# Starting the SBUF tensors that TensorE streams at multiples of 2048 bytes

## The edit

The six 16,384-byte tensors and everything behind them are placed by hand, from the first multiple of 2048 bytes behind the small tensors. In the mixer's list of places xrp, whose size isn't a multiple of 2048 bytes (2 tiles of 515 elements, 4128 bytes with rounding), moves from the head to a place behind the tensors of whole tiles. No instruction, shape, order or wait is changed; addresses alone are.

```diff
-        x = sb("x", [P, KT * SEQ])
-        h_hi = sb("h_hi", [P, KT * SEQ], F32R)
-        h_lo = sb("h_lo", [P, KT * SEQ], F32R)
-        raw = sb("raw", [P, 2 * SLOT])
-        w_hi = sb("w_hi", [P, 2 * SLOT], F32R)
-        w_lo = sb("w_lo", [P, 2 * SLOT], F32R)
         rstd = sb("rstd", [P, SEQ])
...
         spare = sb("spare", [P, 3])
 
 
-        base = -(-nc.sbuf_base // 32) * 32
+        TILE_BYTES = SEQ * 4
+        tiles_at = -(-nc.sbuf_base // TILE_BYTES) * TILE_BYTES
 
         def region(name, shape, dt, at):
             return nc.alloc_sbuf_tensor_at(name, shape, dt, offset=at)
 
         KB2 = SEQ * 4
+        x, h_hi, h_lo, raw, w_hi, w_lo = (region(name, [P, KT * SEQ], dt, tiles_at + n * KT * KB2) for n, (name, dt) in enumerate((
+            ("x", F32), ("h_hi", F32R), ("h_lo", F32R), ("raw", F32), ("w_hi", F32R), ("w_lo", F32R))))
+        assert 2 * SLOT == KT * SEQ
+        base = tiles_at + 6 * KT * KB2
         act_at = base
...
         places = {}
-        for name, size in (("xrp", 2 * XP * 4), ("gt", 4 * KB2), ("xc", 4 * KB2), ("ra", 4 * KB2), ("ib", 4 * KB2),
+        for name, size in (("gt", 4 * KB2), ("xc", 4 * KB2), ("ra", 4 * KB2), ("ib", 4 * KB2),
                            ("th", 4 * KB2), ("qn", 4 * KB2), ("kn", 4 * KB2), ("v", 4 * KB2), ("qT", 4 * KB2),
-                           ("kT", 4 * KB2), ("a", 2 * KB2), ("aT", 2 * KB2), ("bd", 2 * KB2), ("mask", (P + 64) * 4),
+                           ("kT", 4 * KB2), ("a", 2 * KB2), ("aT", 2 * KB2), ("bd", 2 * KB2), ("xrp", 2 * XP * 4), ("mask", (P + 64) * 4),
                            ("st", 128 * 4)):
```

## What the kernel has to compute

```python
def swiglu_ffn(h, w_in, w_out):
    gu = h @ w_in
    g, u = jnp.split(gu, 2, axis=-1)
    return (jax.nn.silu(g) * u) @ w_out
...
        x = x + 0.5 * swiglu_ffn(rms_norm(x, ffn1_norm[l]), ffn1_w_in[l], ffn1_w_out[l])
        h = rms_norm(x, mix_norm[l])
        proj = h @ w_in_proj[l]
...
        y_attn = diff_attention(q, k, v, cos, sin, q_norm[l], k_norm[l], lam,
                                subln_norm[l], lambda_init)
        y_rnn = rg_lru_branch(xr, gate, conv_w[l], conv_b[l], rg_w_a[l], rg_b_a[l],
                              rg_w_x[l], rg_b_x[l], rg_a_param[l])
        x = x + jnp.concatenate([y_attn, y_rnn], axis=-1) @ w_out_proj[l]
        x = x + 0.5 * swiglu_ffn(rms_norm(x, ffn2_norm[l]), ffn2_w_in[l], ffn2_w_out[l])
```

## Where the time went without the edit

| what | value |
|---|---|
| time, median of 3 runs | 942.45 us |
| span of the profiled execution | 940.4 us |
| TensorE matmul busy | 925.7 us (98%), 4154 records |
| TensorE weight load busy | 754.3 us (80%) |
| VectorE busy | 482.5 us (51%) |
| ScalarE busy | 331.2 us (35%) |
| DMA, mean busy share of queue q1 | 26.9% |
| granted TensorE clock in four stretches of the two FFNs | 1.00 |

### One profiled run, no edit

How to read it: one execution, slowest core, us unless ns; L and a number is a source line. 1 busy time by engine, 2 the same in 40 slices (tenths; PEclk the granted TensorE clock), 3 DMA queues, 4 the chain that set the end, 5 groups by cost and what they waited for, 6 DMA issues and landing times.

```text
span 940.4 us, 11101 instructions
## 1 busy us (share of the span) xinstructions
PE 925.7 (98%) x4154; PEld 754.3 (80%) x4154; DVE 482.5 (51%) x712; ACT 331.2 (35%) x526; POOL 3.1 (0%) x25
## 2 busy tenths in 40 slices
PE   8999999999999999999998999999999999999998
PEld 6888888888888888777875678888888888888886
DVE  6754444454444345665879776645444444422321
ACT  7422222332223233356647654333222233212210
POOL 0000000000000000000000000000000000000000
PEclk9999999999999999999999999999999999999999
DMA  7222322222222234222221022222232222232240
GB/s 264 103 90 93 115 106 89 89 89 77 90 93 92 92 95 154 97 82 90 91 90 45 1 90 78 102 89 89 92 108 113 89 89 76 70 115 92 92 144 37
DMA packets 16295, 89.13 MB, mean 95 GB/s; under 512 B 2064, under 2 KB 2192, under 8 KB 8976
## 3 DMA queue, kind: packets, MB, share of 16 engines
q1 hardware_dynamic: 16128, 88.32, 26.9%
q0 software_dynamic: 144, 0.52, 0.2%
HBM read 86.74 MB, written 2.10 MB: 94 GB/s over the span
## 4 chain that ended last, share of the span: by engine, by line
PE 95%; DVE 2%; ACT 1%; DMA 1%; issue 1%; SPq 0%; ACTq 0%
PE bank L976 31%; PE bank L978 30%; PE bank L977 30%; PE bank L1173 1%; PE bank L1116 1%; PE bank L1150 1%; DMA x<-xT_dram 1%; PE bank L1163 0%; DVE h_lo L600 0%; PE bank L1090 0%; DVE small L897 0%; ACT w_hi L342 0%; PE bank L991 0%; ACT sq L519 0%; DVE yr_lo L804 0%
## 5 line engine op out<-in xcount | busy, mean ns | idle before, releaser
L976 PE MATMUL bank<-h_hi,w_hi 128*128 128x512 f32 x768 | 301.5, 393 | 1.4 <-DVE w_lo L588 1.0
L978 PE MATMUL bank<-h_hi,w_lo 128*128 128x512 f32 x768 | 298.9, 389 | 0.0
L977 PE MATMUL bank<-h_lo,w_hi 128*128 128x512 f32 x768 | 298.9, 389 | 0.0
L588 DVE TENSOR_TENSOR w_lo<-raw,w_hi 128x1024 fp32r<-128x1024 f32 (+1 forms) x178 | 188.7, 1101 | 81.3 <-ACT w_hi L342 75.7
L342 ACT ACTIVATE w_hi<-raw 128x1024 fp32r<-128x1024 f32 (+1 forms) x178 | 160.9, 951 | 162.4 <-PE bank L978 162.4
L976 PEld LDWEIGHTS bank<-h_hi,w_hi 128*128 128x128 f32 x768 | 144.2, 188 | 33.5 <-DVE w_lo L588 1.5
L977 PEld LDWEIGHTS bank<-h_lo,w_hi 128*128 128x128 f32 x768 | 144.2, 188 | 31.0 <-issue 1.2
L978 PEld LDWEIGHTS bank<-h_hi,w_lo 128*128 128x128 f32 x768 | 144.2, 188 | 30.2
L976 PE MATMUL bank<-act_hi,w_hi 128*128 128x512 f32 x352 | 138.7, 394 | 0.0
L978 PE MATMUL bank<-act_hi,w_lo 128*128 128x512 f32 x352 | 138.0, 392 | 0.0
L977 PE MATMUL bank<-act_lo,w_hi 128*128 128x512 f32 x352 | 136.6, 388 | 0.0
(11 more groups left out here) (173 smaller groups left out, 657.4 us busy)
## 6 DMA issues: line engine op xcount, KB each, us to landing
raw<-w_in_dram SPq DMA_DIRECT2D x43, 1024.0 KB, 4.8
raw<-w_out_dram SPq DMA_DIRECT2D x32, 704.0 KB, 4.0
raw<-w_qkv_dram SPq DMA_DIRECT2D x6, 1024.0 KB, 4.8
raw<-w_rnn_dram SPq DMA_DIRECT2D x4, 1024.0 KB, 4.8
raw<-w_proj_dram SPq DMA_DIRECT2D x4, 1024.0 KB, 4.7
x<-xT_dram SPq DMA_DIRECT2D x8, 256.0 KB, 6.4
out_dram<-x SPq DMA_DIRECT2D x8, 256.0 KB, 5.1
raw<-w_in_dram SPq DMA_DIRECT2D x4, 256.0 KB, 6.4
```

What stands on the lines that cost most here:

```text
L588: dve.tensor_tensor(w_lo[:, part], raw[:, part], w_hi[:, part].bitcast(F32), ALU.subtract).then_inc(low_made, 1)
L976: pe.matmul(dst, s_hi, m_hi, start=first, stop=False)
L977: pe.matmul(dst, s_hi, m_lo, start=False, stop=False)
L978: return pe.matmul(dst, s_lo, m_hi, start=False, stop=last)
```

## Timing with the edit

The edit hardly moved the run time (-0.43%).

The changed kernel takes 938.53 us (938.0 to 939.74 in 4 runs) beside 942.74 us for the kernel before (942.1 to 943.39 in 4 runs): ratio 0.9957, 95% interval 0.9945 to 0.9969. The span of the profiled execution goes from 940.4 to 936.5 us.

A forecast was written before the change was run, and what follows sets the result against it. The prediction took TensorE's matmul pace to bound the kernel; 2.5 us from act and 1.3 us from yr and ya sum to 3.8 us, giving 938.7 us, between 934.5 and 941.8.

The forecast's parts named there:

- three paces: TensorE steps of three passes: 0.680 us streaming h, 0.687 act, 0.700 ya, each steady, taken as a sign of addresses.
- the distance modulo 2048 bytes: All streams: before, three different distances from a multiple of 2048 bytes; one common distance was to give 0.680 us everywhere.
- Act's term: FFN steps that stream act: 352 steps, each 0.007 us shorter, 2.5 us in all.
- The term of yr and ya: Mixer steps that stream yr and ya: 64 steps, each 0.020 us shorter, 1.3 us in all.
- The rival that would have been slower: All steps: h's old distance is the good one, the new gives 0.700 us; costs 21.9 us, some 964 us; slower: 0.05.
- h become quicker at a multiple: Steps streaming h: might also gain, as no row showed a stream at a multiple of 2048; the range's lower end.
- The rival that act's pace comes from the layout of its weights in slots of 11 tiles: FFN steps streaming act: pace set by weight layout, so little changes; chance of within 0.2% was 0.18.

## Afterwards

### Why the prediction was right, and where it wasn't

The main cause: in the long back-to-back stretches of this kernel (float32r matmuls of 512 columns, each with a weight load of its own) the pace depends on whether the streamed tensor and the weight tensors begin at the same place modulo 256 bytes of their partition. Before the change h did, act began 64 bytes off the weights by that count and ya 96 off, and a step of three passes took 0.680 us with h, 0.687 with act and 0.700 with ya. The change made them all agree; these steps now take 0.680 us, and the kernel went from 942.74 to 938.53 us. Moving act and the mixer's tensors away again, by 128 bytes, brought 0.700 us for act and 946.89 us; moving the weights alone by 32 bytes brought 0.700 us for h as well and 962.97 us; moving everything by 32 bytes left 0.680 us and 939.69 us. In the kernel before, moving only the shared region of act and the mixer to the weights' own place, 128 bytes behind a multiple of 2048, took 939.38 us. Why a different place costs time inside TensorE's work is not shown.

Point by point:

- The prediction held that TensorE bounds the kernel, so that the pace of a matmul is the time. It is: TensorE has 95% of the chain before and after, and the two stretches that stream act became 2.42 us shorter while no other stretch grew.
- It read three paces out of one shape, put them down to where the tensors begin, and expected 0.680 us from one common distance of streams and weights. It didn't settle whether a stream's own place counts or its place beside the weights: one of its rivals had h's own place as the good one. The experiments bear out the common distance, since h slowed to 0.700 us when the weights alone moved and kept 0.680 when everything moved.
- It took the distance modulo 2048 bytes. This step was too narrow: with act 256 bytes off the weights a step still took 0.680 us. That it cost the forecast nothing is luck, since the change brought all streams to distance 0, which satisfies both.
- Act's term, 2.5 us for 352 steps, measured 1.19 + 1.23 = 2.4 us.
- The term of yr and ya, 1.3 us for 64 steps at 0.020 each, was mis-sized: it measured 0.84. The 40 steps that run back to back (8 of yr, 32 of ya) gave 0.80 us, as forecast for them. The 24 that run as pairs between attention units gave 0.04. The first such pair took 1.50 us before and 1.50 after, where 0.040 less was forecast (start us, us; before, then after):

```profile
499.67 0.51 PE L976 MATMUL bank<-yr_hi,w_hi 128*128 128x512 f32 x1
...
500.48 0.40 PE L976 MATMUL bank<-yr_hi,w_hi 128*128 128x512 f32 x1
...
501.17 0.61 PE L1173 MATMUL bank<-v,aT 128*128 128x128 f32 x4
```

```profile
497.88 0.50 PE L975 MATMUL bank<-yr_hi,w_hi 128*128 128x512 f32 x1
...
498.68 0.40 PE L975 MATMUL bank<-yr_hi,w_hi 128*128 128x512 f32 x1
...
499.38 0.60 PE L1172 MATMUL bank<-v,aT 128*128 128x128 f32 x4
```

The second step of this pair took 0.69 us before and still 0.70 after, although yr and the weights now agree. The pace of the back-to-back steps was carried to steps that start behind other matmuls, and there something else sets the pace; what it is isn't settled.

- That the sum met the median (938.7 us forecast, 938.53 measured) is in part luck. Of the 3.8 us forecast, the steps of act, yr and ya gave 3.3. The profiled execution was 3.9 us shorter mainly because it also gained half a microsecond in the first 24 us, which nothing in the forecast stood for. A kernel with x, h, raw and w at the same addresses reached the same point at 24.29 us instead of 23.83, so it belongs to that execution and not to the addresses.
- The rival that would have been slower, 0.700 us everywhere at multiples of 2048, didn't come; nor did h become quicker at a multiple. The rival that act's pace comes from the layout of its weights in slots of 11 tiles falls too: that layout is unchanged, and act takes 0.680 us.

By the Trainium skill, "SBUF — State Buffer", section "Who interferes with whom", PE reads the streamed operand and the weight load through two independent ports, and nothing but VectorE's and GpSimd's shared pair causes contention. By that rule the place of the weights could not slow a stream, and the kernel would have stayed at 942.7 us; the traces don't agree, as moving the weights alone took a step from 0.680 to 0.700 us, and the measurement decides.

### What to carry to other kernels

Where TensorE is the bound, read its pace from the starts of matmuls many steps apart, for each streamed tensor by itself: one shape at several paces, each steady, pointed to addresses here. Put streamed and stationary tensors at the same place modulo 256 bytes (a common offset of 32 or 128 bytes did as well as a multiple of 2048), and keep tensors of odd size, like xrp, out from between them. Here it was worth 1 to 3% of a step's time, 0.4% of the kernel when the change won it for act, yr and ya, and 2.6% when it was lost for all streams; since 32 bytes decide, adding or moving a tensor can win or lose it. Steps that stand between other work, as the pairs of yr do, may gain next to nothing.

### What the runs showed that was not expected

- The loss doesn't grow evenly with the distance: a step lost 0.007 us 64 bytes apart, and 0.020 us at 96, 128, 192 and 224 bytes apart (modulo 256, stream less weights). Other distances weren't run.
- With w_lo alone 32 bytes out of place a step lost the same 0.020 us as with both weight tensors out of place, and the kernel took 963.19 us, though only one load in three is w_lo's. From start to start the pass that ran through w_lo lost 0.001 us, the pass ahead of it, under which w_lo is loaded, 0.013, and the first, which neither runs through w_lo nor has it loaded under it, 0.006.
